# Norm chain of the projection stage: one tile per job, a fused scale and root, and squares added by GpSimd

**Profile.** The page is one execution under the profiler, slowest core; times in us unless marked ns, Lnnn a source line. Parts: engine busy times, 40 slices in busy tenths (PEclk is TensorE's granted clock), DMA queues, the critical chain, the costliest instruction groups (busy, mean ns, idle before and its releaser), DMA issues. The chain is left out here.

```text
span 1650.2 us, 25266 instructions; the slowest of 8 cores (1633.5 to 1650.2 us)
## 1 busy us (share of the span) xinstructions
PE 1387.4 (84%) x9964; PEld 1244.3 (75%) x9964; DVE 800.9 (49%) x1520; ACT 632.6 (38%) x1157; POOL 342.2 (21%) x378
## 2 busy tenths in 40 slices
PE   4779999985798658858879999999998984977968
PEld 1678889863566335548879999999998883767967
DVE  1576426313354286555676445556336642644421
ACT  1455224213455354225545333344344531523310
POOL 0253304102110202221231111011333131501100
PEclk9789999996999669979989999999999997988989
DMA  9557335418960636656234222233545445426974
GB/s 274 183 193 242 115 115 188 145 66 275 310 238 12 224 121 219 204 180 229 93 116 128 87 84 78 83 121 117 170 151 134 159 155 160 151 61 203 313 261 148
DMA packets 117830, 268.45 MB, mean 163 GB/s; under 512 B 11904, under 2 KB 64544, under 8 KB 117584
## 3 DMA queue, kind: packets, MB, share of 16 engines
q1 hardware_dynamic: 89104, 213.81, 40.9%
q10 hardware_dynamic: 21840, 33.03, 6.1%
q0 software_dynamic: 6768, 19.99, 3.3%
HBM read 242.08 MB, written 24.72 MB: 162 GB/s over the span
## 5 line engine op out<-in xcount | busy, mean ns | idle before, releaser
L2853 PE MATMUL body_ps<-body_region,body_w_hi 128*128 128x388 f32 (+1 forms) x2496 | 535.1, 317 | 33.0 <-DVE body_w_lo L2970 18.0
L2853 PEld LDWEIGHTS body_ps<-body_region,body_w_hi 128*128 128x128 f32 x2496 | 414.9, 194 | 36.3 <-DVE body_w_lo L2970 20.4
L2853 PE MATMUL body_ps<-body_region,body_w_lo 128*128 128x388 f32 (+1 forms) x1248 | 357.7, 316 | 0.0
L1536 PE MATMUL proj_ps<-proj_area,proj_w_hi 128*128 128x512 f32 (+2 forms) x1040 | 259.0, 348 | 10.3 <-DVE proj_w_lo L1611 5.6
L2853 PEld LDWEIGHTS body_ps<-body_region,body_w_lo 128*128 128x128 f32 x1248 | 225.8, 193 | 0.0
L1536 PEld LDWEIGHTS proj_ps<-proj_area,proj_w_hi 128*128 128x128 f32 x1040 | 186.6, 196 | 30.5 <-issue 11.2
L2970 DVE TENSOR_TENSOR body_w_lo<-body_w_raw,body_w_hi 128x1024 fp32r<-128x1024 f32 (+1 forms) x132 | 160.2, 1215 | 77.5 <-ACT body_w_hi L2875 77.5
L1536 PE MATMUL proj_ps<-proj_area,proj_w_lo 128*128 128x512 f32 (+2 forms) x520 | 169.6, 346 | 0.0
L2875 ACT ACTIVATE body_w_hi<-body_w_raw 128x1024 fp32r<-128x1024 f32 (+1 forms) x132 | 135.5, 1028 | 69.6 <-PE body_ps L2853 50.1
L3080 DVE SCALAR_TENSOR_TENSOR body_wide<-body_ps,pcol,body_wide 128x255 f32<-128x255 f32 (+1 forms) x176 | 89.3, 547 | 139.8 <-ACT body_wide L2950 138.5
L1611 DVE TENSOR_TENSOR proj_w_lo<-proj_w_raw,proj_w_hi 128x1024 fp32r<-128x1024 f32 x57 | 73.8, 1301 | 98.4 <-ACT proj_w_hi L1552 98.3
(11 more groups left out here) (339 smaller groups left out, 1954.8 us busy)
## 6 DMA issues: line engine op xcount, KB each, us to landing
body_w_raw<-in_w_up SPq DMA_DIRECT2D x60, 512.0 KB, 3.7
ring<-in_w_up SPq DMA_DIRECT2D x44, 512.0 KB, 5.2
gla_w_mod<-in_w_mod ACTq DMA_DIRECT2D x14, 1536.0 KB, 7.4
proj_w_raw<-in_w_a SPq DMA_DIRECT2D x41, 512.0 KB, 3.8
body_w_raw<-in_w_dn SPq DMA_DIRECT2D x32, 512.0 KB, 3.6
ring<-in_w_dn SPq DMA_DIRECT2D x16, 704.0 KB, 6.0
na_w_mod<-in_w_mod ACTq DMA_DIRECT2D x7, 1536.0 KB, 13.2
na_bias<-in_na_bias SPq DMA_DIRECT2D x8, 1280.0 KB, 16.5
```

What stands on the lines that cost most here:

```text
L1536: m = pe.matmul(ps[t % 3][:, at:at + n], wt[t % CUT_W][:, K * P:(K + 1) * P], h, start=(K == 0 and i == 0), stop=(K == KD - 1 and i == 2))
L2853: m = pe.matmul(at(j, s), wt[n % CUTS][:, w], h[s][:, K, :], start=(opens(t, K) and i == 0), stop=(shuts(t, K) and i == 2))
```

**Old kernel.**

| | before |
|---|---|
| median of 3 runs | 1666.89 us |
| the profiled execution | 1652.06 us |
| span of its slowest core | 1650.2 us (others from 1633.5) |
| TensorE matmul busy | 1387.4 us, 84% of the span |
| VectorE busy | 800.9 us, 49% |
| ScalarE busy | 632.6 us, 38% |
| GpSimd busy | 342.2 us, 21% |
| the projection stage | jobs from 53.2 to about 365 us of the span |

**Reference program.**

```python
def rmsnorm(x, g):
    xf = x.astype(jnp.float32)
    y = xf * lax.rsqrt(jnp.mean(xf * xf, axis=-1, keepdims=True) + EPS)
    return (y * g.astype(jnp.float32)).astype(x.dtype)

def modulate(h, shift, scale):
    return h * (1 + scale) + shift
...
        hl = modulate(rmsnorm(xl, g_mix_pre[i]), m_l[0], m_l[1])
        hc = modulate(rmsnorm(xc, g_mix_pre[i]), m_c[0], m_c[1])
...
    qa, ka, va, qb, kb, vb, rb, z_fwd, z_bwd = jnp.split(h @ w_in, cuts, axis=-1)
```

**Modification.**

- Chains 1 and 2 are spread over the context jobs: squares two tiles per job in four jobs (before: four per job in two), norms one tile per job in eight jobs (before: two per job in four). The loads of x move with them.
- The sum of squares of chains 1 to 4 is made by GpSimd instead of VectorE. The squares go to two buffers of their own, `sq`, instead of the three `hf`.
- In chains 1 to 4 VectorE multiplies a tile by scale and root in one scalar_tensor_tensor, ScalarE adds the shift as it writes the high part, and VectorE makes the low part in another scalar_tensor_tensor (product plus shift minus high). The cast on VectorE is gone, and so is GpSimd's subtraction.
- In chain 0 ScalarE writes the high part directly, VectorE makes the modulated value in one tensor_scalar, and the low parts stay shared by VectorE and GpSimd.
- Chains 3 and 4 keep their places in the tables (all eight squares in one job, four and two tiles of norm per job).

```diff
@@ -1358,14 +1358,13 @@
     by_act = [j for j in range(J) if j not in by_dve]
 
     width = [CTXN, HALF_N, HALF_N, WIN, OUTER]
-    stream = [1, 0, 0, 0, 0]
     CHAINS = len(width)
     S, W = start_of["slots"], start_of["window"]
-    square_at = [[], [1] * 4 + [2] * 4, [9] * 4 + [10] * 4, [S] * KD, [S + 6] * KD]
-    means_at = [None, 2, 10, S, S + 6]
-    bcast_at = [None, 3, 11, S + 1, S + 7]
-    norm_at = [[], [4, 4, 5, 5, 6, 6, 7, 7], [12, 12, 13, 13, 14, 14, 15, 15], [S + 2] * 4 + [S + 3] * 4, [W, W, W + 1, W + 1, W + 2, W + 2, W + 3, W + 3]]
-    x_load_at = {10: [(2, 0)], 11: [(2, 1)], 12: [(2, 2)], 13: [(2, 3)], 18: [(3, 0)], 19: [(3, 1)], 20: [(3, 2)], 21: [(3, 3)],
+    square_at = [[], [0, 0, 1, 1, 2, 2, 3, 3], [9, 9, 11, 11, 13, 13, 14, 14], [S] * KD, [S + 6] * KD]
+    means_at = [None, 3, 14, S, S + 6]
+    bcast_at = [None, 4, 15, S + 1, S + 7]
+    norm_at = [[], [5 + d for d in range(KD)], [16 + d for d in range(KD)], [S + 2] * 4 + [S + 3] * 4, [W, W, W + 1, W + 1, W + 2, W + 2, W + 3, W + 3]]
+    x_load_at = {12: [(2, 0)], 14: [(2, 1)], 16: [(2, 2)], 18: [(2, 3)], 23: [(3, 0)], 25: [(3, 1)], 27: [(3, 2)], 29: [(3, 3)],
                  S + 8: [(4, 0), (4, 1)], S + 9: [(4, 2), (4, 3)]}
     due = lambda table, c, t: [d for d in range(KD) if table[c] and table[c][d] == t]
     over_dead = {3: S, 4: W}
@@ -1395,6 +1394,7 @@
         w_hi, w_lo = ([sb(f"{name}_w_{n}{r}", [P, KD * P], F32R) for r in range(CUT_W)] for n in ("hi", "lo"))
         partial = [sb(f"{name}_partial{r}", [P, MOD_COLS]) for r in range(2)]
         hf = [sb(f"{name}_hf{r}", [P, HALF_N]) for r in range(3)]
+        sq = [sb(f"{name}_sq{r}", [P, HALF_N]) for r in range(2)]
         total, stat = sb(f"{name}_total", [P, HALF_N]), sb(f"{name}_stat", [P, 2, 4])
         ps = [pb(f"{name}_ps{r}", [P, 1024]) for r in range(3)]
         ps_ss, ps_root = pb(f"{name}_ps_ss", [P, 16]), pb(f"{name}_ps_root", [P, 512])
@@ -1425,7 +1425,18 @@
             elif c == 0:
                 eng.wait_ge(lo_p, d // 2 + 1)
             else:
-                eng.wait_ge(lo_p, KD // 2 + KD * (c - 1) + d + 1)
+                eng.wait_ge(lo_d, KD // 2 + KD * (c - 1) + d + 1)
+
+        def add_square(eng, c, d):
+            n, here = c * KD + d, total[:, 0:width[c]]
+            eng.wait_ge(sq_s, n + 1)
+            if d:
+                eng.wait_ge(summed, n)
+                eng.tensor_tensor(here, here, sq[d % 2][:, 0:width[c]], ALU.add).then_inc(summed, 1)
+            else:
+                if c:
+                    eng.wait_ge(ss_mm, c)
+                eng.tensor_copy(here, sq[0][:, 0:width[c]]).then_inc(summed, 1)
 
         def evacuated(eng, j):
             if j in by_dve:
@@ -1552,25 +1563,22 @@
                     act.activation(w_hi[t % CUT_W][:], raw[t % RAW_W][:], ACT.Copy).then_inc(whi, 1)
 
                 def squares(c, d):
+                    n = c * KD + d
                     x_loaded(act, c, d)
-                    if d >= 3:
-                        act.wait_ge(summed, c * KD + d - 2)
-                    elif c:
-                        h_split(act, c - 1, KD - 1)
-                        h_split(act, c - 1, KD - 2)
-                    act.activation(hf[d % 3][:, 0:width[c]], x_of(c, d), ACT.Square).then_inc(sq_s, 1)
-
-                def modulate(c, d):
-                    n = c * KD + d
-                    act.wait_ge(tn_s, n + 1)
-                    if c == 0:
-                        if d >= 3:
-                            h_split(act, 0, d - 3)
-                        else:
-                            act.wait_ge(summed, KD)
-                    src = xc[:, d, :] if c == 0 else hf[d % 3][:, 0:width[c]]
-                    act.activation(hf[d % 3][:, 0:width[c]], src, ACT.Identity, scale=net.scale[:, 0, 0, d, stream[c]:stream[c] + 1],
-                                   bias=net.shift[:, 0, 0, d, stream[c]:stream[c] + 1]).then_inc(hf_s, 1)
+                    if n >= 2:
+                        act.wait_ge(summed, n - 1)
+                    act.activation(sq[d % 2][:, 0:width[c]], x_of(c, d), ACT.Square).then_inc(sq_s, 1)
+
+                def context_high(d):
+                    act.wait_ge(tn_s, d + 1)
+                    act.activation(c_hi[:, d, :], xc[:, d, :], ACT.Identity, scale=net.scale[:, 0, 0, d, 1:2],
+                                   bias=net.shift[:, 0, 0, d, 1:2]).then_inc(hi_s, 1)
+
+                def high(c, d):
+                    act.wait_ge(tn_s, c * KD + d + 1)
+                    if c in over_dead:
+                        act.wait_ge(mm, over_dead[c])
+                    act.activation(into[c][0][:, d, :], hf[d % 3][:, 0:width[c]], ACT.Identity, bias=net.shift[:, 0, 0, d, 0:1]).then_inc(hi_s, 1)
 
                 def copy_scaled(o, i, scale):
                     return act.activation(o, i, ACT.Copy, scale=scale)
@@ -1587,7 +1595,7 @@
                 split(0)
                 act.wait_ge(derived, 3)
                 for d in range(KD):
-                    modulate(0, d)
+                    context_high(d)
                 split(1)
                 for t in range(J):
                     split(t + 2)
@@ -1595,7 +1603,7 @@
                         for d in due(square_at, c, t):
                             squares(c, d)
                         for d in due(norm_at, c, t):
-                            modulate(c, d)
+                            high(c, d)
                     if t in by_act:
                         act.wait_ge(mm, t + 1)
                         if t >= 4:
@@ -1610,17 +1618,6 @@
                     dve.wait_ge(whi, t + 1)
                     dve.tensor_tensor(w_lo[t % CUT_W][:], raw[t % RAW_W][:], w_hi[t % CUT_W][:].bitcast(F32), ALU.subtract).then_inc(wlo, 1)
 
-                def add_squares(c, d):
-                    n, here = c * KD + d, total[:, 0:width[c]]
-                    dve.wait_ge(sq_s, n + 1)
-                    if d:
-                        dve.wait_ge(summed, n)
-                        dve.tensor_tensor(here, here, hf[d % 3][:, 0:width[c]], ALU.add).then_inc(summed, 1)
-                    else:
-                        if c:
-                            dve.wait_ge(ss_mm, c)
-                        dve.tensor_copy(here, hf[0][:, 0:width[c]]).then_inc(summed, 1)
-
                 def mean_squares(c):
                     here = slice(0, width[c] // P)
                     dve.wait_ge(ss_mm, c + 1)
@@ -1631,22 +1628,30 @@
                 def normalise(c, d):
                     if not d:
                         dve.wait_ge(bc, c + 1)
-                    if c and d >= 3:
+                    if c == 0:
+                        dve.tensor_tensor(xc[:, d, :], xc[:, d, :], ps_root[:, 0:CTXN], ALU.mult).then_inc(tn_s, 1)
+                        return
+                    if d >= 3:
                         h_split(dve, c, d - 3)
-                    elif c:
-                        dve.wait_ge(summed, KD * (c + 1))
-                    to = xc[:, d, :] if c == 0 else hf[d % 3][:, 0:width[c]]
-                    dve.tensor_tensor(to, x_of(c, d), ps_root[:, 0:width[c]], ALU.mult).then_inc(tn_s, 1)
-
-                def high(c, d):
-                    n, h = c * KD + d, hf[d % 3][:, 0:width[c]]
-                    dve.wait_ge(hf_s, n + 1)
-                    if c in over_dead:
-                        dve.wait_ge(mm, over_dead[c])
-                    dve.tensor_copy(into[c][0][:, d, :], h).then_inc(hi_s, 1)
-                    if c == 0 and d % 2:
-                        dve.wait_ge(hi_s, n + 1)
-                        dve.tensor_tensor(into[0][1][:, d, :], h, into[0][0][:, d, :].bitcast(F32), ALU.subtract).then_inc(lo_d, 1)
+                    else:
+                        h_split(dve, c - 1, KD - 3 + d)
+                    dve.scalar_tensor_tensor(hf[d % 3][:, 0:width[c]], xt[:, d, 0:width[c]], net.scale[:, 0, 0, d, 0:1], ps_root[:, 0:width[c]], ALU.mult, ALU.mult)\
+                       .then_inc(tn_s, 1)
+
+                def low_part(c, d):
+                    dve.wait_ge(hi_s, c * KD + d + 1)
+                    dve.scalar_tensor_tensor(into[c][1][:, d, :], hf[d % 3][:, 0:width[c]], net.shift[:, 0, 0, d, 0:1], into[c][0][:, d, :].bitcast(F32),
+                                             ALU.add, ALU.subtract).then_inc(lo_d, 1)
+
+                def context_low(d):
+                    h = hf[d % 3][:, 0:CTXN]
+                    if d >= 3:
+                        h_split(dve, 0, d - 3)
+                    dve.tensor_scalar(h, xc[:, d, :], net.scale[:, 0, 0, d, 1:2], net.shift[:, 0, 0, d, 1:2], ALU.mult, ALU.add).then_inc(hf_s, 1)
+                    if d % 2:
+                        dve.wait_ge(hf_s, d + 1)
+                        dve.wait_ge(hi_s, d + 1)
+                        dve.tensor_tensor(c_lo[:, d, :], h, c_hi[:, d, :].bitcast(F32), ALU.subtract).then_inc(lo_d, 1)
 
                 def copy_scaled(o, i, scale):
                     return dve.tensor_scalar(o, i, scale, None, ALU.mult)
```

(33 more changed lines are left out.)

**Outcome.** Change in run time: +2.0%.

The kernel became slower: 1705.89 us in the median of 4 runs against 1664.43 us before (4 runs). The ratio is 1.0199, with a 95% interval of 1.0134 to 1.0264, some 33 us; it leaves out disturbed runs, in which the cores of one die ran longer at a lower granted clock, so that of the four after the change it uses two, of 1682.16 and 1699.19 us. That it is slower is clear; how much is known only to several us.

The account below looks back on a forecast made before the run. VectorE was taken to set the pace while norms run: 13 us, the hole from 7 to about 3 and 3 of clock, less 3 for loads, give about 17; 4 to 5 back in chains 3 and 4; net 12, 1655 us, range 1642 to 1669.

Parts of the forecast that it names:

- the step that failed: Context phase norm jobs: VectorE sets the pace, 4.4 us falls to 2.8; 1.6 us excess in 8 jobs goes, 13 us.
- the context phase before: Projection jobs 0 to 24: taken to run from 53 to about 151 us, 98 in all, some 28 us lost.
- The hole ahead of chain 2's mean: Context phase at 101 us: TensorE's wait for the sum of squares shrinks from 7 to about 3 us.
- loads closer to their use: Context phase: loads of x come closer to use, DMA already reaches 310 GB/s in a stretch; 3 us taken back.
- The clock: Context phase, slow stretch behind the hole at 101 us: the clock returns some 3 us.
- Chains 3 and 4: GpSimd adds eight tiles in one job, 11 to 13 us against about 10; TensorE waits twice, 4 to 5 us back.
- The strongest way to the other side: GpSimd's adds stall TensorE in all four chains by 5 us or more, DMA keeps context phase long: 1676 us; slower 0.09.
- The rest of the stage: Rest of the projection stage: runs at TensorE's pace; no gain or loss counted.
- Later stages: Stages after the projection: they only move; no gain or loss of their own counted.

**Why the prediction of a gain was wrong.**

A gain of 12 us was predicted (1655 us); the kernel lost about 33 us. The projection stage ended 30 us later: 17 us more in its context phase (jobs 0 to 24) and 14 us more in its latent phase (jobs 25 to 32), against 0.7 us of an earlier start.

**The main cause, and the step that failed.** The prediction took VectorE's busy time as the length of a norm job (a job in which activation tiles are normed): 4.4 us with two tiles, 2.8 us with one, so that the excess over TensorE's 2.8 us would vanish. After the change a norm job took 4.56 us from one weight split to the next. It was not limited by the sum of one engine's work but by a round trip between two engines that each work in order: ScalarE splits a weight (1.05 us), VectorE makes the low part of the weight (1.23), the low part of the last tile (0.75) and the product of this tile (0.74), and only then can ScalarE write this tile's high part (0.73), evacuate (0.36) and split again (the steps overlap by some tenths in the trace).

Before, the time from split to split was 4.71 us with two tiles. There the forecast's rule could not be told from the round trip, since VectorE was busy in all but 0.57 us of the 4.71. Halving the tiles took VectorE's sum down and left the path nearly as long: it lost the second tile's modulation (0.7 us) and gained the last tile's low part, which the new code puts ahead of the product. The timetable of one tile per job then made it be paid in 16 jobs instead of 8. Over 2.88 us, the length of a job when TensorE sets the pace, that is 8 x 1.83 = 15 us before and at least 16 x 1.68 = 27 us after.

The proof is a run in which only VectorE's order was changed, so that the product is made before the weight part: with the same instructions the norm job fell to 2.88 us, the context phase from 119.5 to 101.7 us, and the whole kernel from 2.0% to 0.6% slower than before. The engine loads that the prediction summed (2.8 us per job) were right; they are reached only when the order lets the engines overlap. A smaller misreading stands beside it: the context phase before was taken to end at about 151 us and to last 98 us; the trace has 155.7 and 102.4.

**The hole ahead of chain 2's mean.** It was forecast to shrink from about 7 to about 3 us, since squares come two at a time. It grew from 5.9 to 10.0 us. Two parts of the change feed it. The last two squares stand in the very job after which TensorE takes the mean, and x for them had not landed: ScalarE waited 5.8 us for it after the change, against 1.3 us before, and loads queued one place earlier took 3.3 us from the context phase (101.8 to 98.5 us, in a kernel that makes the product before the weight part and adds the squares of chains 3 and 4 on VectorE). Then two adds of 1.3 us follow on GpSimd, where VectorE needs 0.7; with the adds on VectorE the hole was 7.7 us. The prediction set 3 us aside for loads closer to their use. The waits for x alone grew by 4.5 us, so this term was, if anything, too small.

**The clock.** The prediction had it return 3 us as the hole closed. The hole grew, and the slow stretch behind it with it. Between 122 and 129 us TensorE ran nothing and the granted clock was 0.65; from 129 to 136 us it was 0.50, the lower of its two levels (1.2 GHz instead of 2.4), and the engine began 16 weight loads there, where it began 60 in a full stretch at 1.00. The Trainium skill, "TensorE: Matmul & The Clock Gate", Part 1, describes the clock as gated by the engine's own activity. By that rule, the trace agrees: the clock is low behind the waits and 1.00 in the unbroken stretches.

**Chains 3 and 4.** Eight adds in one job were priced at 11 to 13 us against a job of 10, and at 4 to 5 us of waiting in all. The mechanism was right and the size was short. GpSimd's first copy and seven adds of chain 3 took 11.3 us, beginning 5 us into the latent phase, and TensorE waited 5.2 and 2.9 us, 8.1 in all. But the latent phase grew by 13.7 us. The missing term is the clock after the waits:

```profile
188.46 1.87 PE L1501 MATMUL proj_ps_ss<-mean,proj_total 128*128 128x1 f32 x8 [5.21 <-POOL proj_total L1435]
190.19 2.05 PE L1547 MATMUL proj_ps<-proj_area,proj_w_hi 128*128 128x512 f32 x4
192.04 1.05 PE L1547 MATMUL proj_ps<-proj_area,proj_w_lo 128*128 128x512 f32 x2
```

Four matmuls in 2.05 us, where four at full clock take 1.07 us. In the phase 24 of 384 matmuls started about 0.41 us apart, where the others were 0.23 apart, 4.5 us in all. A run with the adds on VectorE brought the phase back to 92.1 us (90.7 before), so the adds with what follows from them are the cause of nearly all of it.

**The strongest way to the other side** was named as adds on GpSimd that stall TensorE in all four chains by 5 us or more while DMA keeps the context phase as long as it was, 1676 us. The stalls were 4.7, 10.0, 5.2 and 2.9 us, near to that, but chains 1 and 2 already had 3.3 and 5.9 us of them before, and the context phase did not keep its length. It had the adds as the main cause. They are about half: put back on VectorE they took 18.8 us from the two phases, and making the product before the weight part took 17.8 us from the context phase. The adds' effect in the context phase (6.5 us) was measured with the round trip in place, so the shares need not add. With the product made first and the adds of chains 3 and 4 alone on VectorE, the kernel took 0.9988 of the time before (0.9968 to 1.0009): to undo these two takes the whole loss back, and no gain is left over.

**What was right.** The rest of the stage ran at TensorE's pace, 118.4 us before and after. Later stages moved with it, within what the times resolve: 30 of the some 33 us are the stage's. That the fused steps cost 0.7 to 0.8 us on VectorE held as well (0.74 and 0.78).

What stays open: why two cores (6 and 7) of the profiled run after, of 1699.19 us, lost 32 and 17 us more than the stage's 30, with core 7 at a lower clock late in the program. In the run of 1682.16 us these two took 1676.3 and 1666.2 us, like the others (1670.5 to 1680.0), so the excess is not shown to come from the change. Open too is how the last 8 us of chain 2's hole divide between DMA and GpSimd.

**What to carry to other kernels.**

Before pricing a job by the busiest engine's sum, follow one item around the engines that hand it to each other and look whether the trace's period equals that path: here the trace of before already had it, a split every 4.71 us with 1.97 us in which ScalarE waited for VectorE's product. When the sum and the path are about as long, as here (4.4 and 4.71 us), ask what the change takes off each. If the period is a round trip, spreading the work thinner over more jobs can make it worse, and moving one instruction ahead of the in-order wait can remove it, as it did here. A reduction moved to a slower engine costs most where the consumer takes the sum in the same job: chains 3 and 4 had no wait before, and paid 8.1 us of waits and the slow clock behind them.

**What the runs showed that was not expected.**

VectorE's weight part and GpSimd's adds stretch each other, and in this trace the one that began later was stretched. After the change the weight part took 1.23 us while GpSimd was idle, and also at 119.71, where it began ahead of an add. It took 2.28 us at 122.53, where an add was already running. The pair of adds around them took 3.46 us, where the pair of the next squares took 2.66 us:

```profile
119.71 1.23 DVE L1619 TENSOR_TENSOR proj_w_lo<-proj_w_raw,proj_w_hi 128x1024 fp32r<-128x1024 f32 x1 [2.01 <-ACT proj_w_hi L1563]
...
122.53 2.28 DVE L1619 TENSOR_TENSOR proj_w_lo<-proj_w_raw,proj_w_hi 128x1024 fp32r<-128x1024 f32 x1
```

```profile
120.28 3.46 POOL L1435 TENSOR_TENSOR proj_total<-proj_total,proj_sq 128x512 f32<-128x512 f32 x2 [0.71 <-ACT proj_sq L1570]
```

The Trainium skill, "SBUF — State Buffer", section "Who interferes with whom", says that a VectorE instruction with two inputs in SBUF contends with a GpSimd instruction that reads SBUF. By that rule, the trace agrees: the weight part reads two tiles from SBUF, as does the add.

The kernel before had the same between VectorE's cast and GpSimd's subtraction. In the norm jobs a cast took 0.43 us while GpSimd did nothing and 1.39 us when the subtraction of the tile before was running; the mean of 877 ns that the earlier trace rows show for it mixes the two. The change removed this pair. That was worth little: the stretched cast held the weight part up by only about 0.1 us (split done at 119.21, weight part begun at 119.33).
